# A hybrid decoder step on eight cores: the sample's states decayed, stored and loaded within one step, and three activations transposed by DMA instead of TensorE

### Which function is being tuned?

```python
def _trunk(x, pos, s_a, s_b, s_c, ...):
    h = _rmsnorm(x, w_norm1)
    mix, sa, sb = _token_mix(h, pos, s_a, s_b, w_in, lb, norm_a, norm_b, w_out)
    x = x + mix
    h = _rmsnorm(x, w_norm2)
    ff, sc = _conv_ffn(h, s_c, w_ffn_in, conv_w, conv_b, w_ffn_out)
    x = x + ff
    return _rmsnorm(x, w_norm_f), sa, sb, sc
# in _token_mix, A: f = lb + (1-lb)*sigmoid(W_f h); S_t = diag(f_t) S_{t-1} + (1-f_t) i_t^T; o_t = S_t^T q_t
#                B: S_t = gamma S_{t-1} + k_t v_t^T;                        o_t = S_t^T q_t
# o = [rmsnorm(oA)*norm_a*silu(gA) | groupnorm(oB)*norm_b*silu(gB)];  return o @ w_out, S_A, S_B
# in _conv_ffn: up = h @ w_up; u, g = causal conv(up); return (silu(g) * u) @ w_down
```

### What does the change do?

The decay of a unit of the state (`esc` on GpSimd, `rets` on ScalarE) is issued in the step of its update instead of the next one. SyncE's list is put in a new order: the state's store first, then the transpose of `og`, then the state's load, and the store of `x1` behind them. At the start, the first two units, the fourth tile of `x` and the convolution's weights wait until the projection weights of `GA` have landed. T1 (from tile 3 on), Pog, T2 and `ogTx` go; three transposing DMAs on SyncE's queue write `hT`, `ogT` and `h2T`/`h2st`/`h2S` directly. VectorE multiplies `hT` and `h2` by the norm's weights in place, and the readout's norm weights are multiplied once into `Wout`.

```diff
@@ SyncE
+            def turn_xn(i):
+                e.wait_ge(a_xn, i + 1)
+                e.wait_ge(t_gb, i - 2)
+                e.dma_start_transpose(out=hT[i % 3][:], in_=xn[0][:]).then_inc(m_hT, 16)
+            def turn_og(k):
+                e.wait_ge(d_og, k + 1)
+                if k >= 1:
+                    e.wait_ge(t_y, 2 * k)
+                e.dma_start_transpose(out=ogT[:], in_=og[:].rearrange("p h d -> p (h d)")).then_inc(m_og, 16)
+            def turn_h2(k):
+                e.wait_ge(a_xn2, k + 1)
...
+                e.dma_start_transpose(out=h2dst(k), in_=xn2[:]).then_inc(m_h2, 16)
...
+            e.wait_ge(l_win[GA], 16)
             load_sin(0)
+            load_x(3)
             load_sin(1)
...
             for i in range(2, 17):
                 k1 = i - 3
+                for u in units(i - 1):
+                    store_sin(u)
+                if k1 >= 0:
+                    turn_og(k1)
+                for u in units(i - 1):
+                    if u + 2 <= 15:
+                        load_sin(u + 2)
                 if k1 >= 0:
                     store_x1(k1)
-                for u in units(i - 1):
-                    store_sin(u)
+                if i + 1 < NT:
+                    turn_xn(i + 1)
+                if i + 2 <= 16:
+                    e.wait_ge(d_rope, i)
+                    load_rope(i + 2)
+                if k1 >= 0:
+                    turn_h2(k1)
...
                     load_x(i + 2)
-                if i + 2 <= 16:
-                    e.wait_ge(d_rope, i)
-                    load_rope(i + 2)
-                for u in units(i - 1):
-                    if u + 2 <= 15:
-                        load_sin(u + 2)
                 if k1 >= 0:
                     store_h2(k1)
@@ GpSimd, in step i
-                for u in units(i - 1):
-                    esc(u)
...
                 mvp(k)
+                for u in units(i):
+                    esc(u)
@@ TensorE, in step i
                     Prq(i)
-                    Pog(k1)
                     Prk(i)
                     Py(k1, 0)        # now waits for m_og instead of a_ogT
...
                 Pvb(i)
-                if i + 1 < NT:
-                    T1(i + 1)
-                if k1 >= 0:
-                    T2(k1)
                 Pga(i)
@@ ScalarE, in step i
-                    ogTx(k1)
                     kkx(i)
-                for u in units(i - 1):
-                    rets(u)
...
                 osq(k)
+                for u in units(i):
+                    rets(u)
@@ VectorE
+                    e.wait_ge(m_hT, 16 * (i - 2))
+                    src = hT[i % 3][:]
+                e.tensor_tensor(out=hT[i % 3][:], in0=src, in1=wn1b, op=ALU.mult).then_inc(d_hT, 1)
...
+                e.tensor_tensor(out=h2, in0=h2, in1=wn2b, op=ALU.mult).then_inc(d_h2, 1)
...
+                if i == 2:
+                    e.wait_ge(l_wout, 16)
+                    e.tensor_scalar(out=Wout[:, 0:4, :], in0=Wout[:, 0:4, :], scalar1=nwa, scalar2=None, op0=ALU.mult)
+                    e.tensor_scalar(out=Wout[:, 4:8, :], in0=Wout[:, 4:8, :], scalar1=nwb, scalar2=None, op0=ALU.mult).then_inc(d_wo, 1)
```

More of the change, by code:

```diff
@@ L326, in build_program @@
         l_win = [sem("l_win%d" % i) for i in range(8)]
-        l_wout, l_wnf = sem("l_wout"), sem("l_wnf")
+        l_wout, l_wnf, d_wo = sem("l_wout"), sem("l_wnf"), sem("d_wo")
+        m_hT, m_h2, m_og = sem("m_hT"), sem("m_h2"), sem("m_og")
         l_wfi = [sem("l_wfi%d" % i) for i in range(10)]
@@ L352, in build_program @@
                                                sem("d_og"))
-        t_og, a_ogT, t_y, d_x1 = sem("t_og"), sem("a_ogT"), sem("t_y"), sem("d_x1")
-        a_sq2, p_rs2, a_xn2, t_xn2, d_h2 = sem("a_sq2"), sem("p_rs2"), sem("a_xn2"), sem("t_xn2"), sem("d_h2")
+        t_y, d_x1 = sem("t_y"), sem("d_x1")
+        a_sq2, p_rs2, a_xn2, d_h2 = sem("a_sq2"), sem("p_rs2"), sem("a_xn2"), sem("d_h2")
         a_sinb, d_qz, d_vb, t_so, a_so, t_us, d_us, p_sn, a_sn = (
@@ L398, in store_x1, with h2dst @@
                 n_x1[xslot(k)] += 1
+            def turn_xn(i):
[7 more added lines that the diff above has]
+                e.dma_start_transpose(out=ogT[:], in_=og[:].rearrange("p h d -> p (h d)")).then_inc(m_og, 16)
+            def h2dst(k):
+                return h2T[:, k] if k < 4 else h2st[:] if k < 16 else h2S[:]
+            def turn_h2(k):
+                e.wait_ge(a_xn2, k + 1)
+                if k == 0:
+                    e.wait_ge(t_sc, 2)
+                elif 4 < k < 16:
+                    e.wait_ge(o_h2, 16 * (k - 4))
+                elif k == 16:
+                    e.wait_ge(d_q32, 1)
+                e.dma_start_transpose(out=h2dst(k), in_=xn2[:]).then_inc(m_h2, 16)
             def store_h2(k):
@@ L412, in sync @@
                 load_rope(i)
+            e.dma_start(out=idf[:], in_=idf_d).then_inc(l_idf, 16)
+            e.wait_ge(l_win[GA], 16)
             load_sin(0)
+            load_x(3)
             load_sin(1)
-            e.dma_start(out=idf[:], in_=idf_d).then_inc(l_idf, 16)
-            load_x(3)
             e.dma_start(out=convw[:], in_=convw_d).then_inc(l_convw, 16)
@@ L433, in sync @@
                     load_x(i + 2)
-                if i + 2 <= 16:
-                    e.wait_ge(d_rope, i)
-                    load_rope(i + 2)
-                for u in units(i - 1):
-                    if u + 2 <= 15:
-                        load_sin(u + 2)
                 if k1 >= 0:
                     store_h2(k1)
-            store_x1(14)
             for u in units(16):
                 store_sin(u)
-            store_h2(14)
+            turn_og(14)
+            store_x1(14)
             e.wait_ge(p_S, 16)
@@ L449, in sync @@
                 e.dma_start(out=nhp_d[h] if h < 4 else nrp_d[h - 4], in_=S[:, h, :]).then_inc(o_s, 16)
+            turn_h2(14)
+            store_h2(14)
+            turn_og(15)
+            turn_og(16)
             store_x1(15)
+            turn_h2(15)
             store_h2(15)
+            turn_h2(16)
             store_x1(16)
@@ L606, in pool @@
             rp(1)
+            esc(0)
             for i in range(2, 17):
                 k, k1 = i - 2, i - 3
-                for u in units(i - 1):
-                    esc(u)
                 if i == 16:
@@ L658, in tail @@
                 elif c == 13:
-                    e.wait_ge(t_xn2, 17)
+                    e.wait_ge(m_h2, 16 * 17)
                     e.wait_ge(o_h2, 16 * 12)
@@ L743, in T1 @@
                 e.wait_ge(a_xn, i + 1)
[L744 to L747, removed]
                 for k in range(8):
-                    ins = e.transpose(out=eighthb(t1bank(i), k), in_=xn[first(i)][:, k * 128:(k + 1) * 128], identity=identb)
+                    ins = e.transpose(out=eighthb(t1bank(i), k), in_=xn[i][:, k * 128:(k + 1) * 128], identity=identb)
                 ins.then_inc(t_xn, 1)
@@ L878, in Psc @@
                     e.wait_ge(d_us, units_thru(i))
[L879 to L882, removed]
                 for h in range(8):
@@ L916, in Pu @@
                 ins.then_inc(t_u, 1)
[L918 to L935, removed]
             def Py(k, hf):
                 if hf == 0:
-                    e.wait_ge(l_wout, 16)
+                    e.wait_ge(d_wo, 1)
                     e.wait_ge(a_on, k + 1)
                     e.wait_ge(d_mv, k + 1)
-                    e.wait_ge(a_ogT, k + 1)
+                    e.wait_ge(m_og, 16 * (k + 1))
                     if k == 16:
@@ L1046, in tail @@
                     Psc(16)
-                    Pog(14)
                 elif c == 1:
@@ L1053, in tail @@
                     Po(15)
[L1054 to L1057, removed]
                 elif c == 6:
@@ L1060, in tail @@
                     Py(15, 1)
-                elif c == 8:
-                    Pog(16)
                 elif c == 9:
-                    T2(15)
                     Py(16, 0)
                     Py(16, 1)
-                elif c == 12:
-                    T2(16)
             def Pdn(s, ti, hf, nd, c):
@@ L1151, in sqx @@
                 e.wait_ge(l_x[i % 4], 16 * (i // 4 + 1))
-                if i >= 3:
-                    e.wait_ge(t_xn, i)
+                if i == 3:
+                    e.wait_ge(t_xn, 3)
+                elif i > 3:
+                    e.wait_ge(m_hT, 16 * (i - 3))
                 e.activation(out=xn[first(i)][:], in_=X[i % 4][:], func=AF.Square,
@@ L1244, in onx @@
                 if k >= 1:
-                    e.wait_ge(t_og, k)
+                    e.wait_ge(m_og, 16 * k)
                 else:
@@ L1255, in onx @@
                 ins.then_inc(a_on, 1)
[L1257 to L1263, removed]
             def sq2(k):
@@ L1267, in sq2 @@
                 if k >= 1:
-                    e.wait_ge(t_xn2, k)
+                    e.wait_ge(m_h2, 16 * k)
                 e.activation(out=xn2[:], in_=X[xslot(k)][:], func=AF.Square, accum_out=st[:, 4:5]).then_inc(a_sq2, 1)
@@ L1351, in tail @@
```

(15 more changed lines are left out.)

### What does the profiler show before the change?

The page is one execution under the profiler, slowest core; times in us unless marked ns, Lnnn a source line. Parts: engine busy times, 40 slices in busy tenths (PEclk is TensorE's granted clock), DMA queues, the critical chain, the costliest instruction groups (busy, mean ns, idle before and its releaser), DMA issues.

```text
span 1085.9 us, 20179 instructions; the slowest of 8 cores (1064.5 to 1085.9 us)
## 1 busy us (share of the span) xinstructions
PE 916.1 (84%) x5948; PEld 486.0 (45%) x6000; DVE 703.1 (65%) x1060; ACT 549.4 (51%) x1222; POOL 338.7 (31%) x565
## 2 busy tenths in 40 slices
PE   1868888878889988889688899888999889988897
PEld 1535545544555555554334344343444444434443
DVE  1755766767666676676667427888268882688823
ACT  2435656655666667666646314554135551455511
POOL 4114343333322332234433203343034441344410
PEclk9988999998999998899899999999999999999999
DMA  9992252233222221248949912001130011300012
GB/s 174 190 165 63 83 120 82 82 93 91 92 83 92 91 87 56 91 127 142 188 92 195 195 60 96 6 6 44 39 120 8 6 44 40 115 8 6 4 43 97
DMA packets 33130, 92.85 MB, mean 86 GB/s; under 512 B 3456, under 2 KB 9856, under 8 KB 33024
## 3 DMA queue, kind: packets, MB, share of 16 engines
q1 hardware_dynamic: 25632, 63.77, 18.0%
q0 software_dynamic: 7392, 27.79, 16.1%
HBM read 88.68 MB, written 30.65 MB: 110 GB/s over the span
## 4 chain that ended last, share of the span: by engine, by line
PE 28%; ACT 18%; DMA 18%; DVE 16%; issue 14%; POOL 2%; SPq 1%; ACTq 1%; DVEq 0%; POOLq 0%
PE ps L1083 13%; PE ps L1108 7%; DMA Sin<-ss 6%; DMA RA_win<-w_in 4%; PE ps L778 4%; DVE cc L1761 4%; DVE cc L1764 4%; DMA Wfo<-w_fo 3%; ACT cc L1418 3%; DMA nss<-Sin 2%; ACT og L1253 2%; DMA X<-x 2%; ACT ccS L1443 2%; ACT og L1251 1%; DVE Pc L1488 1%
## 5 line engine op out<-in xcount | busy, mean ns | idle before, releaser
L1108 PE MATMUL ps<-h2T,RA_wfi 128*128 128x512 bf16 x1280 | 288.6, 383 | 5.0 <-DVE cc L1764 3.9
L778 PE MATMUL ps<-RA_win,hT 128*128 128x512 bf16 x784 | 199.6, 406 | 55.0 <-ACT vv L1187 44.4
L1108 PEld LDWEIGHTS ps<-h2T,RA_wfi 128*128 128x128 bf16 x1280 | 124.0, 99 | 151.1 <-issue 13.7
L1083 PE MATMUL ps<-Wfo,actT 128*128 128x512 bf16 x688 | 155.7, 385 | 11.7 <-POOL actT L728 5.8
L1761 DVE SCALAR_TENSOR_TENSOR cc<-ps,convw,cc 128x511 f32<-128x511 f32 x176 | 130.8, 743 | 30.5 <-ACT carry L1423 28.0
L778 PEld LDWEIGHTS ps<-RA_win,hT 128*128 128x128 bf16 x816 | 79.9, 102 | 149.5 <-issue 79.9
L1418 ACT ACTIVATE cc<-ps,convw 128x512 f32<-128x512 f32 x176 | 133.2, 779 | 23.3 <-PE ps L1108 22.3
L1764 DVE SCALAR_TENSOR_TENSOR cc<-ps,convw,cc 128x510 f32<-128x510 f32 x176 | 131.8, 749 | 18.7 <-DVE cc L1761 0.5
L1388 ACT ACTIVATE sgl<-cc 128x512 bf16<-128x512 f32 x88 | 55.5, 631 | 149.9 <-POOL cc L709 129.4
L728 POOL TENSOR_TENSOR actT<-cc,sgl 128x512 bf16<-128x512 f32 x88 | 104.0, 1182 | 81.3 <-DVE cc L1764 71.3
L1083 PEld LDWEIGHTS ps<-Wfo,actT 128*128 128x128 bf16 x704 | 69.6, 99 | 97.0 <-issue 17.7
(11 more groups left out here) (171 smaller groups left out, 1452.1 us busy)
## 6 DMA issues: line engine op xcount, KB each, us to landing
X<-x SPq DMA_DIRECT2D x18, 512.0 KB, 4.7
x1s<-X SPq DMA_DIRECT2D x17, 512.0 KB, 3.0
X<-x1s SPq DMA_DIRECT2D x17, 512.0 KB, 3.3
y<-X SPq DMA_DIRECT2D x17, 512.0 KB, 2.6
RA_win<-w_in POOLq DMA_DIRECT2D x8, 1024.0 KB, 38.4
Sin<-ss SPq DMA_DIRECT2D x16, 512.0 KB, 5.1
nss<-Sin SPq DMA_DIRECT2D x16, 512.0 KB, 4.6
RA_wfi<-w_fi POOLq DMA_DIRECT2D x8, 1024.0 KB, 25.0
```

The costliest lines, as they stand in the source:

```text
L778: ins = e.matmul(bank(bk), lhsT=hT[i % 3][:, k, :], rhs=Win[:, m, k, :], start=k == 0, stop=k == 7)
L1083: return e.matmul(bank(S0 + nd % 3), lhsT=lhs, rhs=Wfo[:, c, hf * 512:(hf + 1) * 512], start=c == 0, stop=c == 21)
L1108: ins = e.matmul(bank(f % 4), lhsT=w, rhs=h2T[:, :, k, :], start=k == 0, stop=k == 7)
```

### How fast was the old version?

| | |
|---|---|
| time before, median of 3 runs | 1091.5 us (1086.98 to 1099.96) |
| profiled execution, its own time | 1087.42 us |
| its span on the slowest core | 1085.9 us (cores 1064.5 to 1085.9) |
| busy: TensorE, VectorE, ScalarE, GpSimd | 84%, 65%, 51%, 31% of the span |
| TensorE busy, 150 to 250, 250 to 350, 350 to 450 us | 81.97, 86.25, 83.64 us |
| granted TensorE clock in these three | 0.97, 0.91, 0.91 |
| DMA engines' mean share in these three | 0.32, 0.28, 0.25 |

### What did the forecast say?

The prediction took TensorE, busy 84 to 86% of a token-mix step, as the bound. 3.5 + 1.5 - 2.5 = 2.5 us a step, 35 us in 14 steps, plus some 4 us at the start, gave 1053 us, range 1022 to 1095.

### Faster or slower?

The kernel now needs 3.9% more time.

The changed kernel takes 1130.67 us (median of 4 runs, 1129.64 to 1168.27), the kernel before 1089.24 us beside it. The ratio is 1.0389, with a 95% interval of 1.0339 to 1.0439: slower by about 3.9%. The run of 1168.27 us was a slow one, with a granted TensorE clock of 0.80 to 0.82 of full speed on one half of the cores, and is not in the ratio. The profiled execution spans 1129.8 us on its slowest core, before 1085.9.

The account below looks back on a forecast made before the run.

Parts of the forecast that it names:

- the sum: Token mix: 3.5 + 1.5 - 2.5 = 2.5 us gained a step, in 14 steps 35 us.
- the feed-forward stages stay as they are: Feed-forward stages after the token mix: claimed unchanged, with no gain or loss counted.
- The way to a slower time: Output projection: a 10 us transposing DMA starts it 7 us later, 2.5 to 3 us more a step, 1130 us; chance 0.17.
- Removing the wait for the states: Token mix: earlier state store and load end TensorE's wait for `vv`; nearly all of 3.5 us a step back.
- The three transposes in a steady step: Token mix: TensorE saves some 1.5 us a step, but waits about 2.5 us longer for `ogT` by DMA.
- The start: Kernel start: holding back the first states frees the DMA queue for the weights, some 4 us gained.
- a few tenths: VectorE's list: the transpose of `xn2` stands in front of `qTx` and may cost a few tenths of a us.

### Why was the prediction wrong?

The main cause: three transposing DMAs on the path fell into the time in which GpSimd's queue loads the feed-forward weights, and landed in 8.99, 33.12 and 24.71 us instead of the 3.1 us of a steady step. TensorE stood still for 30.6 us behind the second and, through VectorE, for 21.6 us behind the third. Over the last four tiles of the token mix the changed kernel went from 8.0 us ahead to 30.7 us behind; the third transpose, of the sample's rows, comes only after that. With the gated readout and the second norm's rows of these four tiles transposed by TensorE again, and all else as changed, the kernel took 1078.11 us, a ratio to the kernel before of 0.977, where the full change has 1.039.

- **The step that failed: the sum counted 14 steady steps and took one landing time for all transposes.** It said that the feed-forward stages stay as they are, and passed over the last four tiles, which are finished while the weights stream. The trace before had the warning: there, a plain 256 KB store of `h2`, issued while the weights moved, took 10.5 us to land, against 2.0 us in a steady step. Nobody waited for it. The change put transposes on the same queue, with TensorE behind them. The store in the kernel before:

```profile
L403 SPq DMA_DIRECT2D h2s<-h2st x1: 319/319/319, 495.2 to 495.2; - x1
...
DMA to landing us min/median/max: 10.5/10.5/10.5
```

- **The way to a slower time was the wrong one.** It was given as 10 us per transpose in every step, 1130 us. The number came out, by luck; the mechanism did not. In steady steps the transpose lands in 3.1 us. Nor do its own terms give 1130 us: 3.5 + 1.5 - 7 is 2 us a step, which makes some 1115 us.
The Trainium skill ("DMA: Bandwidth & Descriptors", section "Queues, rings and completion order") says that a DMA engine goes round between the queues it has work for, packet by packet; the packets of this pair of runs, as the trace counts them, agree. The Trainium skill ("Advanced Engine Details and Errata", section "X-Bar Transpose (TRN2)") says that transposing DMAs are as fast as regular ones; here that holds roughly for a quiet queue (3.1 us against 2.1 us for a plain 256 KB store), and not beside the weights (33.12 us against 8.5 to 11.5 us).
- **Removing the wait for the states: right in kind, mis-sized.** The prediction took nearly all of the 3.5 us a step that TensorE waited for `vv`, an eviction that ScalarE makes only behind its wait for the late load of the states. With the new order of decay, store and load alone, and every transpose on TensorE, the kernel took 1059.17 us, a ratio of 0.960, and the step went from 28.9 to 26.6 us on the slowest core. On the cores whose granted clock was the same before and after, 0.96 to 0.97, the gain is 0.9 to 1.4 us. The rest was hidden behind a second chain: statistics, `hT`, `kT`, `h2` and `qT` on VectorE, for which TensorE then waits 2.4 us a step, where it waited 0.2 before. Moving the product of `h2` behind that of `qT` there, with the last four tiles' transposes on TensorE, was worth 18.1 us, which shows that this chain sets the step.
- **The three transposes in a steady step: the net came out right by luck.** The prediction set 1.5 us gained on TensorE (three groups of 0.61 us are in fact 1.8) against 2.5 us lost on the way through the DMA, a net loss of 1.0 us; the difference of the two kernels' steps is 27.7 - 26.6 = 1.1 us. But both parts were too large. From the end of `og` to the output projection it was to take 2.5 us more than before; in four steps it takes 3.4 to 3.6 us, before 2.8 to 3.1, and 2.3 to 3.1 with only the states' new order. And the time that TensorE saved did not shorten the step: it waits 1.4 us a step for the transposed `og` (170 to 450 us), and 3.3 us for `qT` where it waits 2.4 with its own transposes. For that last wait the prediction had allowed a few tenths.
- **The start: right at first, and lost again.** The first store of `x1` comes at 109.75 instead of 112.95 us, 3.2 us sooner, against 4 expected; over the eight cores it is 1.6 us in the median. At the next tile 0.2 us are left, and at the one after the kernel is 3.1 us behind: a load of 1 MB of weights is issued at 152.93 us, the transpose of `og` beside it lands in 6.9 us, and TensorE waits 5.7 us. It is the main cause on a small scale. The kernel with only the states' new order is 11.9 us ahead of the full change there. How much of this falls to that one transpose, to the others and to the scaling of the output weights on VectorE (2.5 us at 94.5 us) was not separated.

What stays open: why 3.8 to 6.7 us pass between the issue of a transpose beside the weights and its first packet, where 1.1 us pass in a steady step. Stores still under way on the same queue explain a part of it for tile 14; for tile 13 and the sample's rows the packet records show none. Open is also whether the lower clock of the slowest cores before came from their waits.

### What carries over to other kernels?

Before an on-chip move is turned into a DMA, look up how long plain DMAs of the same queue take to land in every stage, and above all where bulk loads run; a steady stage says nothing about the change of stages. If the move stands on the path, keep the old way for the tiles that meet the bulk loads: here 8 of 48 transposes decided between 4% slower and 2% faster. And ask whether the move pays at all: with all 48 on TensorE, and only the states' order changed, this kernel was 4% faster. A wait that is removed is worth only the distance to the next chain; look for what ends just behind it. Last, read a step on all cores before a gain is booked: here the slowest core of the kernel before showed 2.3 us where cores of a like clock showed 0.9 to 1.4.

### What was not expected of the hardware?

- A transposing DMA of 256 KB from SBUF to SBUF landed in 3.1 us in quiet steps, with 1.2 us of it in its issue on SyncE; beside loads of weights it took up to 33.12 us.
- Two queues took turns, one packet each, at either length of the weight packets: 1,047 weight packets of 4,096 bytes, or 1,158 of 1,024, passed with 1,024 transposing packets of 256 bytes.
- Cutting the weights' packets to a quarter (7,392 to 19,040 packets for the same 27.79 MB) left the 1 MB weight loads nearly as fast: a median of 27.7 us to landing against 25.9. The larger loads, which came at other moments, took longer (for 2 MB 28.9 us against 23.2).
- While TensorE stood still from 510 to 540 us its granted clock was 0.51, the lower level, against 0.89 in the same stretch before. The output projection right after it took 5.84 us, in a steady step 3.61.
